# Row maxima, unit waits, row stores and spare products around the router of an encoder layer

### What does this kernel compute?

```python
def token_mixer(a, ...):
    c_q, c_kv, k_r, u = split(a @ w_in, [384, 640, 704])     # latents, shared rope key, pool channels
    q = (rms_norm(c_q) @ w_uq) ; k, v = (rms_norm(c_kv) @ w_ukv)   # 4 heads, 128 + 64 (rope) wide
    q, k = rope(rms_norm(q)), rope(rms_norm(k with k_r))
    attn = softmax(q @ k.T * scale) @ v                      # bidirectional
    pool = (window_mean(u, 2 / 4 / 8 / 16) - u) @ w_pool * pool_scale   # one window for each of 4 groups
    return concat(attn, pool) @ w_out

def hier_moe(a, ...):                                        # 32 experts of width 256 in 4 groups of 8
    group = top1(softmax(a @ w_group_router + b))
    two experts = top2(softmax((a @ w_expert_router + b)[group]))
    return sum over the two: gate * (silu(a @ w_gate[e]) * (a @ w_up[e])) @ w_down[e]

h = x + token_mixer(rms_norm(x)) ; y = h + hier_moe(rms_norm(h))
```

### What does the change do?

Six edits, all in the hand-written orders and waits:

- VectorE takes the row maxima of unit 0 ahead of the scaling of pool group 3 instead of behind it (`mixed(g)` and `row_maxima(m)` are the old loop bodies as functions).
- TensorE makes `windows(2)` right behind `windows(1)` instead of behind the rope transposes.
- `out_part` of tile i waits for `o_lo_done` of its own second unit (NT + i + 1) instead of tile 0 waiting for all 12.
- ScalarE's stores no longer wait for the store before. The gate stores count on two semaphores, one for each buffer; `gate_row(i)` waits for the store of tile i - 2, as before.
- TensorE issues 4 spare products ahead of the last `ranks` and 8 behind it.
- SP waits for the last gate rows to be computed (`gates_done`), not stored, ahead of pair 3's gate weights. The store of the empty slot table counts on `router_in` (now 6 transfers) instead of a semaphore of its own.

```diff
@@ SP
-            sp.wait_ge(gates_stored, 16 * NT)
+            sp.wait_ge(gates_done, NT)
             sp.wait_ge(idx_done, 16)
             load_pair(sp, 3, 0, range(2))
@@ TensorE, start of attention
             pe.wait_ge(q_sq, NT)
             windows(1)
+            windows(2)
             pe.wait_ge(qT_done, NT)
             head_transposes(NT - 1, k_n, kn_done, kn_tr)
...
             rope_transposes(NT - 1)
-            windows(2)
             pe.wait_ge(rT_done, NT)
             mix(1)
@@ TensorE, out_part
                     if i == 0:
                         pe.wait_ge(exp_done, 2 * len(units))
-                        pe.wait_ge(o_lo_done, len(units))
+                    pe.wait_ge(o_lo_done, NT + i + 1)
@@ TensorE, behind the projection
             pe.wait_ge(h_done, 2 * NT)
+            keep_clock(4)
             ranks(last)
+            keep_clock(8)
             first_slots()
@@ ScalarE
             def store_row(i):
-                if i >= 1:
-                    act.wait_ge(rows_stored, 16 * i)
                 act.wait_ge(h_done, 2 * (i + 1))
...
             def store_gates(i):
                 act.wait_ge(gates_done, i + 1)
-                if i >= 1:
-                    act.wait_ge(gates_stored, 16 * i)
-                act.dma_start(gate_table[...], ...).then_inc(gates_stored, 16)
+                act.dma_start(gate_table[...], ...).then_inc(gates_stored[i % 2], 16)
@@ VectorE
-            for g in range(NG):
+            def mixed(g):
                 dve.wait_ge(mix_mm, g + 1)
...
+            for g in range(NG - 1):
+                mixed(g)
+            row_maxima(0)
+            mixed(NG - 1)
+            for m, (s, hp, qt) in enumerate(units):
+                n = SEQS[s]
+                if m >= 1:
+                    row_maxima(m)
@@ GpSimd, gate_row and ahead of the first pair
                 if i >= 2:
-                    pool.wait_ge(gates_stored, 16 * (i - 1))
+                    pool.wait_ge(gates_stored[i % 2], 16 * (i // 2))
...
-            pool.wait_ge(gates_stored, 16 * NT)
+            for b in range(2):
+                pool.wait_ge(gates_stored[b], 8 * NT)
```

More of the change, by code:

```diff
@@ L194, in build @@
         consts_in, vecs_in, vecs_tr, gains_set = (sem(n) for n in ("consts_in", "vecs_in", "vecs_tr", "gains_set"))
-        gains_in, setup_dram = sem("gains_in"), sem("setup_dram")
+        gains_in = sem("gains_in")
         x_in = [sem(f"x_in{b}") for b in range(2)]
@@ L233, in build @@
             sem(n) for n in ("wts_done", "slot_a_done", "slot_b_done", "slot_mm", "more_mm"))
-        rows_stored, gates_stored, slots_stored = (sem(n) for n in ("rows_stored", "gates_stored", "slots_stored"))
+        rows_stored, slots_stored = sem("rows_stored"), sem("slots_stored")
+        gates_stored = [sem(f"gates_stored{b}") for b in range(2)]
         total_mm, counts_done, router_in = sem("total_mm"), sem("counts_done"), sem("router_in")
@@ L374, in build @@
         N_GAINS = 7
-        N_ROUTER = 5
+        N_ROUTER = 6
         block = ctx.enter_context(nc.Block(no_gpsimd_drain=True))
@@ L392, in small_tables @@
                 sp.dma_start(slot_table.rearrange("(a b) c -> a (b c)", a=P),
-                               a["slots"].rearrange("(a b) c -> a (b c)", a=P)).then_inc(setup_dram, 16)
+                               a["slots"].rearrange("(a b) c -> a (b c)", a=P)).then_inc(router_in, 16)
             load_x(0)
@@ L1155, in store_gates @@
                 act.wait_ge(gates_done, i + 1)
-                if i >= 1:
-                    act.wait_ge(gates_stored, 16 * i)
-                act.dma_start(gate_table[i * P:(i + 1) * P, :], gate_rows[:, i % 2, :, :].rearrange("t j n -> t (j n)")).then_inc(gates_stored, 16)
+                act.dma_start(gate_table[i * P:(i + 1) * P, :], gate_rows[:, i % 2, :, :].rearrange("t j n -> t (j n)")).then_inc(gates_stored[i % 2], 16)
             def slot_gates(i):
@@ L1390, in part, with row_maxima @@
                 dve.tensor_tensor(h_sb[:, i, cols], ps[:, 7, :], x_res[:, cols], ALU.add).then_inc(part_done, 1)
-            for m, (s, hp, qt) in enumerate(units):
-                n = SEQS[s]
+            def row_maxima(m):
+                n = SEQS[units[m][0]]
                 for u in range(2):
@@ L1741, in _ @@
                 w_out_low(q)
-            pool.wait_ge(setup_dram, 16)
             pool.wait_ge(router_in, 16 * N_ROUTER)
```

### What did one profiled run look like?

How to read it: one execution, slowest core, us unless ns; L and a number is a source line. 1 busy time by engine, 2 the same in 40 slices (tenths; PEclk the granted TensorE clock), 3 DMA queues, 4 the chain that set the end, 5 groups by cost and what they waited for, 6 DMA issues and landing times.

```text
span 591.6 us, 9327 instructions
## 1 busy us (share of the span) xinstructions
PE 531.5 (90%) x3212; PEld 395.3 (67%) x3213; DVE 230.3 (39%) x624; ACT 161.2 (27%) x416; POOL 155.1 (26%) x245
## 2 busy tenths in 40 slices
PE   4899999999989999999898999979978998897873
PEld 4887987987637767878787855646654565555541
DVE  4753242351757865526766232222212222222111
ACT  6734334332534323224454111111110111111000
POOL 0232231221531400002443422231314133222112
PEclk9999999999989999999987999989999999998988
DMA  8731010022321211159915999999999999999993
GB/s 340 278 97 38 0 37 1 0 72 78 98 83 71 72 37 35 37 197 412 385 42 205 330 348 402 396 400 403 397 384 376 387 391 421 418 411 386 373 374 82
DMA packets 34867, 137.43 MB, mean 232 GB/s; under 512 B 12680, under 2 KB 13339, under 8 KB 22758
## 3 DMA queue, kind: packets, MB, share of 16 engines
q1 hardware_dynamic: 25024, 121.29, 52.8%
q0 software_dynamic: 8160, 12.62, 7.4%
q10 hardware_dynamic: 1622, 2.73, 1.2%
HBM read 130.21 MB, written 21.80 MB: 257 GB/s over the span
## 4 chain that ended last, share of the span: by engine, by line
PE 51%; DMA 40%; DVE 3%; ACT 2%; issue 2%; POOL 1%; SPq 0%; ACTq 0%; POOLq 0%; DVEq 0%
DMA expert_w<-in_w_gate 18%; DMA expert_w<-in_w_down 18%; PE ps L527 8%; PE ps L528 8%; PE ps L532 8%; PE ps L725 3%; PE ps L647 3%; PE ps L633 3%; PE ps L967 2%; DMA token_gates<-gate_rows 2%; PE ps L650 2%; PE ps L710 2%; PE ps L893 1%; DMA token_rows<-h_sb 1%; PE ps L978 1%
## 5 line engine op out<-in xcount | busy, mean ns | idle before, releaser
L893 PE MATMUL ps<-expert_w,xT 128*64 128x256 f32 x992 | 115.9, 392 | 11.1 <-DMA expert_w<-in_w_up 3.4
L893 PEld LDWEIGHTS ps<-expert_w,xT 128*64 128x64 f32 x992 | 84.7, 142 | 45.5 <-issue 20.4
L909 PE MATMUL ps<-expert_w,hT 128*64 128x512 f32 x240 | 55.1, 597 | 16.6 <-DVE hT L1593 13.4
L1211 ACT ACTIVATE s_act<-ps,gate 128x256 f32<-128x256 f32 x18 | 8.5, 474 | 211.3 <-PE ps L893 198.7
L1586 DVE SCALAR_TENSOR_TENSOR hid<-s_act,gate,ps 128x256 f32<-128x256 f32 x18 | 12.0, 665 | 128.3 <-ACT s_act L1211 128.3
L909 PEld LDWEIGHTS ps<-expert_w,hT 128*64 128x64 f32 x240 | 19.5, 137 | 42.5 <-issue 39.6
L527 PE MATMUL ps<-w_in_hi,aT_hi 128*128 128x384 f32 (+2 forms) x120 | 43.7, 369 | 0.0
L1604 DVE SCALAR_TENSOR_TENSOR y_sb<-g_rows,gate,ps 128x1024 f32<-128x1024 f32 x15 | 19.2, 1281 | 57.7 <-PE ps L909 43.3
L528 PE MATMUL ps<-w_in_lo,aT_hi 128*128 128x384 f32 (+2 forms) x120 | 40.9, 345 | 0.0
L1114 ACT ACTIVATE p_sb<-ps,a_stat 128x512 f32<-128x512 f32 (+1 forms) x24 | 14.8, 616 | 55.7 <-DVE a_stat L1403 55.3
L1807 POOL DMA_INDIRECT out<-y_sb,idx_put x17 | 17.2, 1015 | 45.7 <-issue 33.3
(11 more groups left out here) (249 smaller groups left out, 1019.5 us busy)
## 6 DMA issues: line engine op xcount, KB each, us to landing
expert_w<-in_w_up SPq DMA_DIRECT2D x32, 1024.0 KB, 9.4
expert_w<-in_w_gate SPq DMA_DIRECT2D x30, 1024.0 KB, 8.9
expert_w<-in_w_down SPq DMA_DIRECT2D x30, 1024.0 KB, 9.2
w_in_raw<-in_w_in SPq DMA_DIRECT2D x8, 608.0 KB, 8.5
w_out_raw<-in_w_out SPq DMA_DIRECT2D x8, 512.0 KB, 4.1
token_rows<-h_sb ACTq DMA_DIRECT2D x5, 512.0 KB
x_sb<-in_x_prompt SPq DMA_DIRECT2D x4, 512.0 KB, 11.1
x_res<-in_x_prompt SPq DMA_DIRECT2D x4, 512.0 KB, 3.3
```

The source lines that it names most:

```text
L893: mm = pe.matmul(ps[r, GU_BANK[q.o], g * FH:(g + 1) * FH], xT[:, q.o, k, r], w_gu(j, b, lane, k, g), start=(k == 0), stop=(k == KD - 1))
L909: mm = pe.matmul(ps[r, Y_BANK[q.o] + half, :], hT[:, q.o, k, r], w_dn(b, lane, k, half), start=(k == 0), stop=(k == 1))
```

### What were the times without the change?

| what | before |
|---|---|
| median of 3 runs | 595.63 us |
| lowest and highest run | 593.43, 597.86 us |
| the profiled execution's own time | 593.3 us |
| its span, first to last instruction | 591.6 us |
| mean granted TensorE clock in it | 0.973 of full |
| TensorE busy, share of the span | 90% |
| DMA bytes | 137.43 MB |

### What did the forecast say?

Bound by when a serial path through all engines reaches the first pair, then by weight streaming. Terms 3.5 + 0 + 1.0 + 3.5 + 0.5 + 0.8 = 9.3 us off 595.63 gave 586.3 us, range 582.5 to 591.

### What happened to the run time?

Run time went down by 0.89%.

The changed kernel takes **588.1 us** (median of 12 runs, 586.4 to 593.86) against 594.78 us for the kernel before in the same sessions (592.03 to 598.83): a ratio of **0.9911, 95% interval 0.9886 to 0.9936**, or 3.8 to 6.8 us less. Forecast were 9.3 us less, 586.3, with a range of 582.5 to 591.0. Its profiled execution took 586.4 us, 6.9 less than that of before.

What follows compares the result with a forecast made beforehand.

Steps and rivals of the forecast that it cites:

- Row maxima: Attention start: unit 0's reductions fit VectorE's gap before group 3; 1.85 us from the gap plus 1.7 from clock, taken 3.5.
- Windows of group 2: Ahead of the last key transposes: 12 products move into a 1.20 us gap; gain nothing, since mix(3) waits for ScalarE's copies.
- Own units: Output projection start: tile 0 needs units 0 and 6, not 11; TensorE's wait goes, 1.0 us, bounds 0.9 and 1.0.
- It goes whole: Output projection start: TensorE's wait for the memset behind VectorE's last o_low disappears entirely, 1.0 us.
- Unchained stores: Projection tile 4: ScalarE no longer waits for store landings; the 1.65 us gap and slow products behind it go, 3.5 us.
- rival 2: Projection: the store's wait reappears on GpSimd's gate rows; sum 5.8 us, or 589.8 us; chance 0.12.
- Spare products: Last ranks: twelve products in TensorE's gaps keep the clock up for first_slots; 0.5 us, between 0.9 and -1.2.
- Rival 1: Tail: clock held at first_slots falls one stretch later, on the first pair; sum 6.8 us, or 588.8 us; chance 0.20.
- Weight queue: Pair 3's gate weights: no 5.4 us wait for the gate store, partly filling the stream's hole; 0.8 us, between 0 and 2.5.
- Rivals 3 and 4: Rival 3: expert stage hangs on its stream, 594.6 us, chance 0.09; rival 4: slot-token scatters starve, 601.3 us, chance 0.04.

Runs made afterwards that it cites:

- three edits: Changed kernel with the router-bias wait moved to the first route, window 3's copies ahead of the waiting w_out copy, two scatters ahead of first gathers: 585.77 us, 0.9881.

### Why was the prediction right, and where its sum was too large?

The sign and the range held, and for the six edits together so did the mechanism: what is saved ahead of the first pair comes off the end. That it does so one for one is not shown for single edits. With the maxima put back, the store waits put back and the bias wait moved, the first pair came 1.9 us later, 3.9 us later and 1.1 us sooner, and the medians lie 4.8, 2.6 and 0.5 us above the 587.97 of the changed kernel; the stretch behind the first pair varies by up to 4.5 us between profiles. Summed over the stages, the mean of the three profiles of before against the two of the changed kernel: A 34.67 - 31.75 = 2.9, B 0.15, C 11.80 - 8.43 = 3.4, D 0.0, together 6.4 us; the whole time shows 3.8 to 6.8. That the forecast of 586.3 missed by only 1.8 us is in part luck: the median of before came out 0.85 us below the one that the forecast was taken from. Term by term against 9.3:

- **Row maxima, 3.5: mechanism right, size a draw.** The gap's 1.85 came as worked out, down to the 0.2 us left over. The 1.7 us for the clock were taken as what a gap of 2 us brings each time. Of four profiles with that gap (three of before, one with the maxima put back) the clock fell in two. The term is 1.85 or some 3.5, 2.9 in the mean of before's three.
- **Windows of group 2, 0: right**, the reason in part. Of the 1.20 us closed, 0.78 came back at once ahead of `mix(1)`, a wait for VectorE that the prediction does not name. The rest ended at the wait it does name, for ScalarE's copy behind a w_out copy that waits for its load: with that copy moved (three edits) the last mix starts at 18.20, with the windows in their old place at 18.55.
- **Own units, 1.0: wrong; 0.15.** The step that failed is "It goes whole". It followed TensorE's wait to VectorE's last o_low and memset, but not the wait that stands on VectorE right behind that memset, for the router's biases, which nothing reads before tile 0's route. In the trace of before it had ended unseen while VectorE waited for the products, by 256.59 + 3.3 = 259.9, some 0.5 us ahead of the sum at 260.37, so that little more than this could come off. In the changed kernel the sum starts 257.27 - 253.46 = 3.81 us behind the load's issue, against 3.78 before, so next to nothing did. With the wait moved to its reader, B fell by 1.1 us.
- **Unchained stores, 3.5: right**, 3.4. Gap and low clock came in all three profiles of before and again when the waits were put back. GpSimd's gate rows wait for no store now, so rival 2 has nothing for it.
- **Spare products, 0.5: wrong; nothing.** The slow slot products of the earlier trace rows were that one execution's. Rival 1 did not come true either: the first pair took 14.08 us at a granted clock of 1.00. Its 588.8 us is near the time measured, by other terms.
- **Weight queue, 0.8: wrong; nothing**, three times over: the load's own wait for pair 2 ended as late, the hole was the scatters' and not for want of loads, and even without the hole the next load waits for the first pair's down products. The sentence on the rule of the Trainium skill (DMA: Bandwidth & Descriptors, Issuing engines are not separate DMA queues) was the better guide: transfers started by different engines run on the same 16 DMA engines and interleave there. The traces agree: without GpSimd's scatters SyncE's loads ran at 406 and 385 GB/s where it had been 160 and 189. That a load issued sooner does not land sooner is not in the page's words but was drawn from them, and it held: loads issued 4 us sooner landed 16.0 us after their issue instead of 9.4.
- **Rivals 3 and 4.** The gains do reach the end: pair 3's down weights go out at 344.62 instead of 351.82 (350.63 and 352.13 in the other two profiles of before), and the end is 6.9 us earlier. The scatters did not starve: GpSimd waited 6.88 us for them, until 336.60, against 7.39 and 344.21.

What stays open: why a gap of 1.60 to 2.43 us in tile 4 was followed by a low clock in four profiles of four, and one of 2.05 at unit 0 in two of four. The Trainium skill (TensorE: Matmul & The Clock Gate, What's actually happening) says that the monitor runs freely and does not start with the kernel; two profiles of one kernel that differ at one gap agree with that, but no run here shows why the other gap never escaped. The tail speaks for a draw as well: there the clock fell in all fourteen profiles, but at no fixed place, from about 317.7 in the first profile of before, 4.4 us ahead of the last `m_sum` product, to about 319.6 with the gate stores waited for, 4.0 us behind it.

### What carries over to other kernels?

When a wait is removed, read on in the code of the engine that is waited for until the next wait, even one that the trace shows as ended: it may only have been hidden. A fall of the granted clock behind a gap should be priced from several profiles of the same kernel, since one profile shows one draw. And before a hole in a stream is booked as time, ask what makes it and what the load behind it waits for.

### What did the runs show of the hardware that was not expected?

Four scatters of slot tokens pulled the weight stream from some 410 GB/s to between 37 and 190 for about 4 us, with the engines' share at up to 1.55 in one window and 0.42 in the next; with two of them the lowest window of that stretch was 287 GB/s, with none 385. And with the same weights to load, the stream from the first pair to the end took 262.6 to 267.1 us over these fourteen profiles (the kernel before 262.7 to 267.0, the changed one 263.0 twice), with rates that differ by some 4% over 50 us at a full share (383 and 399 GB/s). Against that, A, B and C each repeat within some 0.5 us where neither an edit nor the clock sets the profiles apart; D lies between 25.19 and 26.59 us, with the tail's clock and the landing of the gathers.
